# Two matmuls instead of three per input in the up projections, the first projection taken four tiles wide and two inputs at a time, and a new table of turns

## The chip, the cores and the metric

The kernel runs on one core of a Trainium2 chip. The metric is the device time of one execution in microseconds (us), as the median of several runs. Its engines are TensorE (PE in the profile, with its weight loads as PEld), VectorE (DVE), ScalarE (ACT), GpSimd (POOL, hardly used here) and SyncE (SP), whose queue issues most DMAs.

## The reference, cut to what matters

A token sequence of 256 tokens (272 with 16 meta tokens ahead) of width 1024 runs through four layers, each with residual and RMS norm, in float32:

```python
x = first_block(x, ...)     # multi-head latent attention (8 heads), then a gated linear recurrence
for layer in range(2):      # second_block
    h = _rmsnorm(x, a_norm_attn[i]); z = h @ a_w_in[i]          # or the block-sparse layer's own
    x = x + jnp.concatenate([o_self, o_mem], axis=-1) @ a_w_out[i]
    x = x + _sq_relu_mlp(_rmsnorm(x, a_norm_mlp[i]), a_w_up[i], a_w_down[i])   # 1024 -> 4096 -> 1024
return _rmsnorm(x, final_norm)
```

The change touches how three of its products are carried out: the first one of the first block (`a_in`, 1024 wide to 14 tiles of 128 columns), `_sq_relu_mlp`'s first product (`up`, 32 tiles in each of the two layers) and, in its order alone, the output projection (`out2`) of the first attention layer.

## The kernel before

Every product in full precision is done with numbers split in two: `hi` is the value rounded to the TensorE's fast float format (fp32r), `lo` is the rest. An input tile of 128 features times a weight tile of 128x128 takes three matmuls into the same bank (`three`): hi x hi, operand_lo x weights_hi, operand_hi x weights_lo. Operands lie as `[features, tokens]`, so a matmul streams 256 or 272 token columns past a loaded weight tile.

The weights come as a stream of 252 units (`weight_units`) of 1024 columns, mostly 8 inputs times one output tile, so 24 matmuls. SP loads unit v into one of five raw buffers; ScalarE copies it to `weights_hi` (`split_weights`), VectorE subtracts and rounds to `weights_lo`, in six buffers each; TensorE projects. A load waits until VectorE has done the split five units back, and ScalarE's split until TensorE has done the unit six back.

What each engine does between the splits is an order written out beforehand: `timetable` gives every step a time (in units of the stream) and sorts. TensorE's times are formulas; ScalarE's and VectorE's stand in the table `TIMES`, one number for each step in the order in which the program names them. At equal readiness nothing is reordered: each engine works its list from first to last.

The start. `FIRST_WEIGHTS` cuts units 0 and 1 (four inputs times two tiles each) in five pieces of 256 or 512 columns. `FIRST_TILES` loads the eight input tiles in five DMAs. ScalarE and VectorE go through the eight inputs (`input_a`: the operand's hi and lo), with the pieces' splits between them, then split units 2, 3 and 4 with the squares of the inputs between and behind them (`squares_a`, `add_square`). TensorE does units 0 and 1 input by input (`tile_by_inputs`), then units 2 and 3. The sum of the squares then goes through TensorE (`mean`, L983), ScalarE (`root`, L1235), VectorE (`rstd`, L1750) and TensorE again (`spread`, L1043), and ScalarE writes it as rows (`row`); `mean` stands behind unit 3 on TensorE and `spread` behind unit 4.

The attention heads of the first layer follow within units 15 to 24; VectorE masks, normalizes and splits between its weight splits.

The first attention layer (`in2`, layer 0) has six `diff` heads. `SLOTS_0` says behind which unit each head's scores, turns and values stand on TensorE. A head's scores go to banks 3 and 4 and are read out by VectorE (L2133). Heads 4 and 5 both have their scores behind unit 85. Its output projection, `out2`, takes units of four inputs times two tiles (`half_inputs`), output tile by output tile; units 92 to 95 take the second four inputs, of which the last two come from the last heads (`sub_turn`, L1172, then ScalarE's hi and VectorE's lo).

The up projections are units 96 to 127 and their like, mixed with `down` units. Two up tiles share one bank (columns 0:256 and 256:512), three banks take turns, so six tiles are under way. After a pair VectorE reads the bank with relu and the row of the norm (`relu`, L1692), ScalarE squares it (L1204) and makes the hi (L1192), VectorE the lo.

## Time and profile before

| what | us |
|---|---|
| median of 3 runs (819.57 to 819.78) | 819.76 |
| the profiled execution, its own time | 819.86 |
| its span, first to last instruction | 818.1 |
| TensorE busy | 804.5 (98%) |
| VectorE busy | 582.0 (71%) |
| ScalarE busy | 531.8 (65%) |

The span and the time of the profiled execution differ by 1.76 us; the execution lies 0.1 us over the median. A matmul's row has a length that includes its way through the array, and the rows overlap, so the rate is read from the starts. Each line number in a row is a line of the kernel; most helpers record many operations under one line (L1192 is ScalarE's copy, L1686 VectorE's two-tensor operation, L1692 its scalar-and-two-tensor operation).

### The profile page before, as it was taken

How to read it: one execution, taken by the hardware profiler on the slowest of the kernel's cores; microseconds unless marked ns; L12 is line 12 of the kernel's file. 1: busy time of each engine (PE TensorE's matmuls, PEld its weight loads, DVE VectorE, ACT ScalarE, POOL GpSimd, SP SyncE). 2: the span in 40 equal slices, each digit the busy share in tenths (PEclk: the TensorE clock that was granted, in tenths of full speed). 3: DMA queues.
4: the chain of work that ended last, by engine and by line, in shares of the span. 5: the costliest groups of instructions: out<-in, count | busy, mean ns of one | idle time of the engine just before them, and what ended most of it. 6: DMA issues, size and time to landing. Idle time of an engine off the chain costs nothing.

```text
span 818.1 us, 15677 instructions
## 1 busy us (share of the span) xinstructions
PE 804.5 (98%) x6360; PEld 772.2 (94%) x6360; DVE 582.0 (71%) x1073; ACT 531.8 (65%) x977; POOL 0.2 (0%) x4
## 2 busy tenths in 40 slices
PE   8999999999999999999999999999999999999997
...
GB/s 322 185 87 155 104 107 213 172 206 178 184 207 136 124 154 178 106 258 171 205 191 181 181 150 159 155 180 129 130 104 181 205 182 260 184 197 182 186 100 51
DMA packets 39960, 137.90 MB, mean 169 GB/s; under 512 B 4560, under 2 KB 5328, under 8 KB 39888
## 3 DMA queue, kind: packets, MB, share of 16 engines
...
HBM read 135.83 MB, written 1.05 MB: 167 GB/s over the span
## 4 chain that ended last, share of the span: by engine, by line
PE 84%; DVE 11%; ACT 2%; issue 1%; DMA 1%; ACTq 0%; DVEq 0%
PE bank L777 21%; PE bank L779 21%; PE bank L778 21%; PE bank L782 5%; PE bank L784 5%; PE bank L783 5%; DVE weights_lo L1686 3%; PE bank L1114 2%; DVE temp L1686 1%; DVE temp L1689 1%; DMA weights_raw<-stream_dram 1%; DVE operand_lo L1686 1%; DVE operand_lo L1692 1%; DVE temp L1892 1%; ACT weights_hi L1192 1%
## 5 line engine op out<-in xcount | busy, mean ns | idle before, releaser
L777 PE MATMUL bank<-operand_hi,weights_hi 128*128 128x256 f32 (+1 forms) x1604 | 458.4, 286 | 2.2 <-DVE weights_lo L1686 1.4
L779 PE MATMUL bank<-operand_hi,weights_lo 128*128 128x256 f32 (+1 forms) x1604 | 454.2, 283 | 0.0
L778 PE MATMUL bank<-operand_lo,weights_hi 128*128 128x256 f32 (+1 forms) x1604 | 454.0, 283 | 0.0
L1192 ACT ACTIVATE weights_hi<-weights_raw 128x1024 fp32r<-128x1024 f32 (+3 forms) x255 | 260.3, 1040 | 158.8 <-PE bank L779 97.9
L1686 DVE TENSOR_TENSOR weights_lo<-weights_raw,weights_hi 128x1024 fp32r<-128x1024 f32 (+3 forms) x255 | 300.1, 1201 | 84.5 <-ACT weights_hi L1192 84.0
L777 PEld LDWEIGHTS bank<-operand_hi,weights_hi 128*128 128x128 f32 x1604 | 303.4, 189 | 8.1 <-issue 4.5
L779 PEld LDWEIGHTS bank<-operand_hi,weights_lo 128*128 128x128 f32 x1604 | 303.8, 189 | 0.0
L778 PEld LDWEIGHTS bank<-operand_lo,weights_hi 128*128 128x128 f32 x1604 | 302.5, 189 | 0.0
L782 PE MATMUL bank<-weights_hi,operand_hi 128*128 128x512 f32 (+1 forms) x300 | 97.5, 325 | 0.0
L784 PE MATMUL bank<-weights_hi,operand_lo 128*128 128x512 f32 (+1 forms) x300 | 96.7, 322 | 0.0
L783 PE MATMUL bank<-weights_lo,operand_hi 128*128 128x512 f32 (+1 forms) x300 | 96.4, 321 | 0.0
L782 PEld LDWEIGHTS bank<-weights_hi,operand_hi 128*128 128x128 f32 x300 | 56.5, 188 | 5.7 <-issue 0.7
L784 PEld LDWEIGHTS bank<-weights_hi,operand_lo 128*128 128x128 f32 x300 | 56.4, 188 | 4.9
L783 PEld LDWEIGHTS bank<-weights_lo,operand_hi 128*128 128x128 f32 x300 | 56.5, 188 | 4.7
L1686 DVE TENSOR_TENSOR operand_lo<-temp,operand_hi 128x512 fp32r<-128x512 f32 (+2 forms) x48 | 28.2, 601 | 34.2 <-ACT operand_hi L1192 34.2
L1692 DVE SCALAR_TENSOR_TENSOR temp<-bank,rows 128x512 f32<-128x512 f32 x32 | 21.8, 687 | 24.9 <-PE bank L779 22.2
L1192 ACT ACTIVATE operand_hi<-residual,vectors 128x256 fp32r<-128x256 f32 (+1 forms) x48 | 22.5, 505 | 21.6 <-DVE residual L1686 21.4
L1192 ACT ACTIVATE operand_hi<-temp 128x512 fp32r<-128x512 f32 (+2 forms) x48 | 26.7, 560 | 5.1 <-DVE temp L1692 3.1
L1498 ACT ACTIVATE temp<-temp,softmax_stats 128x128 f32<-128x128 f32 (+1 forms) x48 | 21.2, 445 | 7.8 <-DVE softmax_stats L2133 7.8
L1692 DVE SCALAR_TENSOR_TENSOR operand_lo<-residual,vectors,operand_hi 128x256 fp32r<-128x256 f32 (+1 forms) x48 | 21.5, 487 | 5.8 <-ACT operand_hi L1192 5.7
L1686 DVE TENSOR_TENSOR residual<-residual,bank 128x512 f32<-128x512 f32 (+1 forms) x24 | 14.5, 603 | 15.2 <-PE bank L779 14.9
L1204 ACT ACTIVATE temp<-temp 128x512 f32<-128x512 f32 x32 | 19.8, 618 | 7.8 <-DVE temp L1692 7.8
...
## 6 DMA issues: line engine op xcount, KB each, us to landing
...
```

The lines of the kernel that those rows point to most:

```text
L777: e.matmul(to, w_h, x_h, start=start, stop=False, skip_group_check=True)
L778: e.matmul(to, w_h, x_l, start=False, stop=False, skip_group_check=True)
L779: return e.matmul(to, w_l, x_h, start=False, stop=stop, skip_group_check=True)
L782: e.matmul(to, x_h, w_h, start=start, stop=False, skip_group_check=True)
L783: e.matmul(to, x_h, w_l, start=False, stop=False, skip_group_check=True)
L784: return e.matmul(to, x_l, w_h, start=False, stop=stop, skip_group_check=True)
L1114: mm = e.matmul(bank[b][:, at:at + nk], qt[p0:p0 + DH, q0:q0 + nq], kt[p0:p0 + DH, 0:nk], start=True, stop=True, skip_group_check=True)
L1192: return e.activation(to, of, ACT.Copy, bias=0.0, **scale)
L1204: return e.activation(to, of, ACT.Square, bias=0.0, scale=scale)
L1498: e.activation(prob[:, at:at + nk], src, ACT.Exp, bias=st[:, 4 * j:4 * j + 1], scale=-1.0, accum_out=st[:, 4 * j + 1:4 * j + 2]).then_inc( ...
L1686: return e.tensor_tensor(to, a, b, op)
L1692: return e.scalar_tensor_tensor(to, a, s, b, op0, op1)
```

## The change

1. **Up projections.** hi and lo of an operand now lie in one tensor, `operand[:, 0]` and `operand[:, 1]`. `two_sums` streams both past `weights_hi` in one matmul of 2x256 columns, into both halves of a bank, and the hi alone past `weights_lo` into the first half. So each tile has a bank of its own, still of three. ScalarE copies the second half into `temp` (`second_sums`), VectorE adds the first half to it (`add_up`), and that frees the bank; `relu` now reads `temp`.
2. **The first projection.** The first four tiles are taken together, in four units of two inputs times four tiles, cut in nine pieces. The weight pieces and the inputs are loaded by turns, one piece first, and the squares stand between the pieces.
3. **Order.** `TIMES` has new numbers throughout; the read-outs of units 1 and 2 are no longer held back behind the first norm's row (`hold`), those of 3 and 4 still are; head 5 of the first attention layer has its scores and turns one unit later; `out2`'s second half units in that layer go input by input over both tiles.

The core of the diff; of `TIMES` one line stands for all:

```diff
-FIRST_WEIGHTS = [(0, 0, 256), (0, 256, 256), (0, 512, 512), (1, 0, 512), (1, 512, 512)]
+FIRST_WEIGHTS = [(0, 0, 256), (0, 256, 256), (0, 512, 512), (1, 0, 512), (1, 512, 512), (2, 0, 512), (2, 512, 512),
+                 (3, 0, 512), (3, 512, 512)]
+FIRST_UNITS = 4
 FIRST_TILES = [(0, 1), (1, 1), (2, 2), (4, 2), (6, 2)]
...
-    halves("a_in", 0, 0)
-    rows_of("a_in", 0, range(2, 11))
+    units.extend(Unit("a_in", 0, k0, 2, 0, 4) for k0 in range(0, 8, 2))
+    rows_of("a_in", 0, range(4, 11))
...
-SLOTS_0 = ((7, 9, 11), (8, 10, 12), (13, 15, 18), (14, 16, 19), (17, 19, 20), (17, 19, 21))
+SLOTS_0 = ((7, 9, 11), (8, 10, 12), (13, 15, 18), (14, 16, 19), (17, 19, 20), (18, 20, 21))
...
-    ("scalar", "root"): (7.5, 13.12, 12.75, 33.2, 38.33, 72.5, 99.5, 165.5, 192.5),
...
+    ("scalar", "root"): (6.5, 12.5, 12.67, 33.4, 35.67, 71.5, 101.5, 163.75, 193.67),
...
-    hold(a + 5.06, range(a + 1, a + 5))
+    hold(a + 5.06, range(a + 3, a + 5))
...
+        if w.kind == "up" and w.k0 + w.nk == 8:
+            scalar("second_sums", v)
+            vector("add_up", v)
...
-        op_hi = [sb(f"operand_hi{i}", [P, DT, T1], F32R) for i in range(3)]
-        op_lo = [sb(f"operand_lo{i}", [P, DT, T1], F32R) for i in range(3)]
+
+        operands = [sb(f"operand{i}", [P, 2, DT, T1], F32R) for i in range(3)]
+        op_hi, op_lo = ([o[:, part] for o in operands] for part in range(2))
...
+            def two_sums(b, w_h, w_l, x, start, stop):
+
+
+                e.matmul(pair(bank[b][:, 0:2 * SEQ]), w_h, x, start=start, stop=False, skip_group_check=True)
+                return e.matmul(bank[b][:, 0:SEQ], w_l, x[:, 0], start=False, stop=stop, skip_group_check=True)
...
+                turns = [(j, k) for j in range(2) for k in range(4)]
+                if w.kind == "out2" and w.layer == 0 and w.k0:
+                    turns.sort(key=lambda jk: jk[1])
+                for j, k in turns:
...
+            def up_tiles(v):
+
+                w = UNITS[v]
+                x = operands[OPERAND["up", w.layer]]
+                pe.wait_ge("weights_lo", v)
+                for j, b in enumerate(bank_of(v)):
+                    if w.k0 == 0:
+                        take(b)
+                    for k in range(w.nk):
+                        wait_input(v, w.k0 + k)
+                        w_h, w_l = weights(v, k, j)
+                        i = two_sums(b, w_h, w_l, x[:, :, w.k0 + k, 0:SEQ], w.k0 + k == 0, w.k0 + k == 7)
...
+            def second_sums(v):
+                w = UNITS[v]
+                for m, b in zip(range(w.m0, w.m0 + w.nm), bank_of(v)):
+                    if m > 5:
+                        act.wait_ge("hidden", w.layer, m - 6)
+                    else:
+                        act.wait_ge("total", f"mlp_{w.layer}")
+                    act.wait_ge("sum", "up", w.layer, m)
+                    copy(up_sum(m), bank[b][:, SEQ:2 * SEQ], scale=1.0).then_inc(
+                        *done("second_sums", ("second_sum", w.layer, m)))
...
+            act.wait_ge("cleared")
+            split_weights(*FIRST_WEIGHTS[0], piece=0)
             for k in range(DT):
                 input_a(k)
-                for i in [(0,), (1,), (2,), (), (3,), (), (4,), ()][k]:
-                    v, a, size = FIRST_WEIGHTS[i]
-                    split_weights(v, a, size, piece=i)
-            act.wait_ge("cleared")
-            split_weights(2)
-            for k in range(DT):
+                split_weights(*FIRST_WEIGHTS[k + 1], piece=k + 1)
+                if k > 3:
+                    squares_a(k - 4)
+            split_weights(FIRST_UNITS)
+            for k in range(4, DT):
                 squares_a(k)
-                if k in (3, 6):
-                    split_weights(2 + k // 3)
...
+            def add_up(v):
+
+                w = UNITS[v]
+                for m, b in zip(range(w.m0, w.m0 + w.nm), bank_of(v)):
+                    dve.wait_ge("second_sum", w.layer, m)
+                    t = up_sum(m)
+                    tt(t, t, bank[b][:, 0:SEQ], ALU.add).then_inc(*done("added_up", ("evacuated", "up", w.layer, m)))
...
-                stt(pair(temp[2 + m // 2 % 3][:, 0:512]), pair(bank[bank_of(v)[0]][:, 0:512]), 0.0,
-                    R2.unsqueeze(1).to_broadcast([P, 2, SEQ]), ALU.max, ALU.mult).then_inc(
-                    *done("hidden", ("relu", w.layer, m), ("evacuated", "up", w.layer, m + 1)))
+                for k in (m, m + 1):
+                    dve.wait_ge("evacuated", "up", w.layer, k)
+                t = pair(temp[2 + m // 2 % 3][:, 0:512])
+                stt(t, t, 0.0, R2.unsqueeze(1).to_broadcast([P, 2, SEQ]), ALU.max, ALU.mult).then_inc(
...
+            load_piece(0)
+            load_tiles(0)
+            load_tiles(1)
+            load_piece(3)
+            load_tiles(2)
+            load_piece(5)
+            load_tiles(3)
+            load_piece(7)
+            load_tiles(4)
+            load_piece(8)
+            load_weights(FIRST_UNITS)
...
```

How the change stands on the engines, at three places. First ScalarE at the start, from the second input on (`operand`: an input's hi; `weights_hi`: a piece's; L1204 and L1261 are squares). Before:

```order
L1192 ACTIVATE operand_hi0<-residual,vectors 128x272 [waits x_landed1]
L1192 ACTIVATE weights_hi0<-weights_raw0 128x256 [waits first_weights_landed1]
L1192 ACTIVATE operand_hi0<-residual,vectors 128x272 [waits x_landed2]
L1192 ACTIVATE weights_hi0<-weights_raw0 128x512 [waits first_weights_landed2]
L1192 ACTIVATE operand_hi0<-residual,vectors 128x272
L1192 ACTIVATE operand_hi0<-residual,vectors 128x272 [waits x_landed3]
L1192 ACTIVATE weights_hi1<-weights_raw1 128x512 [waits first_weights_landed3]
L1192 ACTIVATE operand_hi0<-residual,vectors 128x272
L1192 ACTIVATE operand_hi0<-residual,vectors 128x272 [waits x_landed4]
L1192 ACTIVATE weights_hi1<-weights_raw1 128x512 [waits first_weights_landed4]
L1192 ACTIVATE operand_hi0<-residual,vectors 128x272
L1192 ACTIVATE weights_hi2<-weights_raw2 128x1024 [waits weights_landed2,statistics]
```

Now:

```order
L1249 ACTIVATE operand0<-residual,vectors 128x272 [waits x_landed1]
L1249 ACTIVATE weights_hi0<-weights_raw0 128x512 [waits first_weights_landed2]
L1249 ACTIVATE operand0<-residual,vectors 128x272 [waits x_landed2]
L1249 ACTIVATE weights_hi1<-weights_raw1 128x512 [waits first_weights_landed3]
L1249 ACTIVATE operand0<-residual,vectors 128x272
L1249 ACTIVATE weights_hi1<-weights_raw1 128x512 [waits first_weights_landed4]
L1249 ACTIVATE operand0<-residual,vectors 128x272 [waits x_landed3]
L1249 ACTIVATE weights_hi2<-weights_raw2 128x512 [waits first_weights_landed5]
L1261 ACTIVATE temp0<-residual 128x272
L1249 ACTIVATE operand0<-residual,vectors 128x272
L1249 ACTIVATE weights_hi2<-weights_raw2 128x512 [waits first_weights_landed6]
L1261 ACTIVATE temp1<-residual 128x272
```

Where a piece of 512 columns came with every second input, one comes with each, and the squares begin behind the fifth input's instead of behind a whole unit's split.

Second, TensorE in the up projection, a tile of eight inputs. Before (the first two inputs of the third tile):

```order
L777 MATMUL bank6<-operand_hi0,weights_hi2 128x256 [waits weights_lo]
L778 MATMUL bank6<-operand_lo0,weights_hi2 128x256
L779 MATMUL bank6<-operand_hi0,weights_lo2 128x256
L777 MATMUL bank6<-operand_hi0,weights_hi2 128x256
L778 MATMUL bank6<-operand_lo0,weights_hi2 128x256
L779 MATMUL bank6<-operand_hi0,weights_lo2 128x256
```

Now (the first three inputs of the fourth tile, whose bank the first tile had):

```order
L803 MATMUL bank5<-operand0,weights_hi3 128x512 [waits added_up,weights_lo]
L804 MATMUL bank5<-operand0,weights_lo3 128x256
L803 MATMUL bank5<-operand0,weights_hi3 128x512
L804 MATMUL bank5<-operand0,weights_lo3 128x256
L803 MATMUL bank5<-operand0,weights_hi3 128x512
L804 MATMUL bank5<-operand0,weights_lo3 128x256
```

Three matmuls for an input became two, one of them over 512 columns, and a wait for `added_up` (VectorE's `add_up`) stands ahead of each tile from the fourth on.

Third, TensorE at the scores of heads 4 and 5 (bank3, bank4 from `arena`) behind unit 85. Before:

```order
L784 MATMUL bank2<-weights_hi1,operand_lo0 128x256
L1114 MATMUL bank3<-arena 128x128 [waits rotated,masked]
L1114 MATMUL bank3<-arena 128x256
L1114 MATMUL bank4<-arena 128x128 [waits masked]
L1114 MATMUL bank4<-arena 128x256
L1114 MATMUL bank3<-arena 128x128 [waits masked]
L1114 MATMUL bank3<-arena 128x256
L1114 MATMUL bank4<-arena 128x128 [waits masked]
L1114 MATMUL bank4<-arena 128x256
L782 MATMUL bank2<-weights_hi2,operand_hi0 128x256 [waits values_read,weights_lo]
```

Now:

```order
L809 MATMUL bank2<-weights_hi1,operand0 128x256
L1171 MATMUL bank3<-arena 128x128 [waits rotated,masked]
L1171 MATMUL bank3<-arena 128x256
L1171 MATMUL bank4<-arena 128x128 [waits masked]
L1171 MATMUL bank4<-arena 128x256
L807 MATMUL bank2<-weights_hi2,operand0 128x256 [waits values_read,weights_lo]
```

The second four, for head 5, moved behind unit 86; the wait on `masked` (VectorE's reading of the banks) stands there now.

## Rows read from the trace of the kernel before

**Rows 1.** The page: busy time by engine.

```profile
PE 804.5 (98%) x6360; PEld 772.2 (94%) x6360; DVE 582.0 (71%) x1073; ACT 531.8 (65%) x977; POOL 0.2 (0%) x4
```

**Rows 2.** Busy time by stretch: stretch, length, engines (count), PE clock, DMA, GB/s.

```profile
34.30:109.00 74.70, 73.51 (x573) 69.81 (x572) 72.31 (x235) 55.72 (x149) 0.00 (x0) 1.00 0.33 108
109.00:242.00 133.00, 132.84 (x1091) 132.29 (x1090) 119.14 (x197) 105.05 (x174) 0.00 (x0) 1.00 0.60 194
344.00:478.00 134.00, 134.00 (x1135) 134.00 (x1135) 76.12 (x80) 68.12 (x80) 0.00 (x0) 1.00 0.59 189
```

**Rows 3.** Waits of PE, the whole run: for whom, us, times, longest.

```profile
PE bank L777 <- DVE weights_lo L1686: 1.4, 3, 0.9
...
PE bank L1043 <- DVE cols L1750: 1.2, 1, 1.2
```

**Rows 4.** Timeline of PE: the first and last start of two unbroken runs.

```profile
395.56 0.28 PE L777 MATMUL bank<-operand_hi,weights_hi 128*128 128x256 f32 x1
...
494.96 0.28 PE L777 MATMUL bank<-operand_hi,weights_hi 128*128 128x256 f32 x1
...
789.99 0.40 PE L782 MATMUL bank<-weights_hi,operand_hi 128*128 128x512 f32 x1
...
802.31 0.40 PE L784 MATMUL bank<-weights_hi,operand_lo 128*128 128x512 f32 x1
```

**Rows 5.** Timeline of the start: first input's hi, first matmul, two weight pieces.

```profile
3.29 0.52 ACT L1192 ACTIVATE operand_hi<-residual,vectors 128x272 fp32r<-128x272 f32 x1
...
5.43 0.74 PE L777 MATMUL bank<-operand_hi,weights_hi 128*128 128x272 f32 x1
...
5.93 0.42 ACT L1192 ACTIVATE weights_hi<-weights_raw 128x256 fp32r<-128x256 f32 x1 [0.60 <-DMA weights_raw<-stream_dram]
...
7.51 0.63 ACT L1192 ACTIVATE weights_hi<-weights_raw 128x512 fp32r<-128x512 f32 x1 [0.74 <-DMA weights_raw<-stream_dram]
...
8.92 0.39 PE L777 MATMUL bank<-operand_hi,weights_hi 128*128 128x272 f32 x1 [0.91 <-DVE weights_lo L1686]
```

**Rows 6.** DVE's groups of the first 20.8 us: busy, mean ns.

```profile
L1692 DVE SCALAR_TENSOR_TENSOR operand_lo<-residual,vectors,operand_hi 128x272 fp32r<-128x272 f32 x8 | 3.8, 498 | 1.5 <-ACT operand_hi L1192 1.5
...
L1686 DVE TENSOR_TENSOR temp<-temp 128x272 f32<-128x272 f32 x7 | 3.1, 439 | 0.3
L1686 DVE TENSOR_TENSOR weights_lo<-weights_raw,weights_hi 128x512 fp32r<-128x512 f32 x3 | 2.1, 689 | 1.4 <-ACT weights_hi L1192 1.4
```

**Rows 7.** Timeline of DVE at the first norm.

```profile
21.27 3.49 DVE L1686 TENSOR_TENSOR weights_lo<-weights_raw,weights_hi 128x1024 fp32r<-128x1024 f32 x3
...
25.59 0.17 DVE L1750 RECIPROCAL cols<-cols 128x3 f32<-128x3 f32 x1
```

**Rows 8.** Timeline of PE at the same place.

```profile
20.76 0.83 PE L983 MATMUL bank<-constants,temp 128*128 128x1 f32 x6 [0.16 <-DVE temp L1686]
...
25.90 0.56 PE L1043 MATMUL bank<-constants,cols 16*128 16x16 f32 x3 [1.18 <-DVE cols L1750]
```

**Rows 9.** Timeline of PE: scores of heads 4 and 5, and unit 86.

```profile
308.22 1.47 PE L1114 MATMUL bank<-arena 64*128 64x128 f32 x8 [0.83 <-DVE softmax_stats L2133]
309.63 0.39 PE L782 MATMUL bank<-weights_hi,operand_hi 128*128 128x256 f32 x1
```

**Rows 10.** Timeline of PE in unit 92, the last inputs of out2.

```profile
333.08 0.39 PE L777 MATMUL bank<-operand_hi,weights_hi 128*128 128x256 f32 x1 [0.86 <-DVE operand_lo L1692]
```

**Rows 11.** ACT's groups from 344 to 401 us: busy, mean ns.

```profile
L1192 ACT ACTIVATE weights_hi<-weights_raw 128x1024 fp32r<-128x1024 f32 x22 | 22.8, 1054 | 15.1 <-PE bank L779 14.4 <-DMA weights_raw<-stream_dram 0.8
...
L1192 ACT ACTIVATE rows<-bank 128x256 f32<-128x256 f32 x1 | 0.4, 384 | 1.0 <-PE bank L1043 1.0
```

**Rows 12.** DVE's groups from 344 to 401 us: busy, mean ns.

```profile
L1686 DVE TENSOR_TENSOR weights_lo<-weights_raw,weights_hi 128x1024 fp32r<-128x1024 f32 x23 | 27.4, 1222 | 9.6 <-ACT weights_hi L1192 9.6
L1692 DVE SCALAR_TENSOR_TENSOR temp<-bank,rows 128x512 f32<-128x512 f32 x8 | 5.4, 688 | 5.7 <-PE bank L779 5.6
...
L1686 DVE TENSOR_TENSOR temp<-temp 128x256 f32<-128x256 f32 x1 | 0.4, 426 | 0.0
```

248 lines of the change are left out of this document (129 added, 119 removed), and 44 rows, old and new, of the table TIMES.

## Prediction, made before the changed kernel ran

> **What bounds the kernel now.** I read the page first, then busy time by stretch, the waits of TensorE, and the timelines around its few gaps. The page [rows 1] shows TensorE busy 98% of the span and VectorE 71%. Since matmul rows overlap, I take the rate from starts. In the up and down projections of 256 columns, 840 matmuls start between 395.56 and 494.96 us, so 99.40/840 = 118.3 ns each; near the end 54 matmuls of 512 columns start from 789.99 to 802.31, 12.32/53 = 232.5 ns each [rows 4]. Twice the columns cost 1.965 times the time: a matmul costs nearly its columns, and 4.1 ns of fixed cost. From 344 to 478 us TensorE never pauses, while VectorE is busy 76 of 134 us and ScalarE 68 [rows 2]. So three things can move the end: TensorE's columns, its waits, and in one stretch VectorE. That stretch is 34.3 to 109 us, the heads of the first layer: VectorE is busy 72.3 of 74.7 us (97%), TensorE 73.5 [rows 2]. Named waits of TensorE are few: 1.4 us for weights, nearly all at the start, 1.2 for the first norm's reciprocal [rows 3], 0.83 for a bank's reading [rows 9] and 0.86 for an operand [rows 10].
>
> **The up projections' matmuls.** 64 tiles times 8 inputs = 512 groups. Each was 3 x 118.3 = 354.9 ns; now 232.5 + 118.3 = 350.8. Saved: 4.1 ns x 512 = **2.1 us**, all on TensorE's unbroken stretch. The columns are the same, 768; one weight load of three goes, but it lay under the matmuls. The moving operand is now two runs of 256 columns, 2176 numbers apart in a partition; no row shows such a read. If each run cost the fixed part again the gain is 0; if the wide matmul ran at the rate of [rows 4], 2.1. I take 2.1, since 512 columns in a row are the nearest row.
>
> The Trainium skill (TensorE: Matmul & The Clock Gate, section Back-to-back issue gap) gives an isolated matmul's gap as the columns over 2.4 GHz plus about 2.5 ns. By it a merged pair would save 2.5 ns and the whole 1.3 us; its 109 ns for 256 columns is less than the 118.3 that the rows show, so the rows decide.
>
> **What the up projections add elsewhere.** 64 copies on ScalarE, at 384 ns (a 128x256 read from a bank [rows 11]) = 24.6 us, and 64 adds on VectorE, at 426 ns [rows 12] = 27.3 us, less what relu gains by reading `temp` (nothing assumed). From 344 to 478 us some 30 tiles lie, so ScalarE goes from 68 to about 80 of 134 us and VectorE from 76 to about 89 [rows 2]. Both fit. The new wait: a tile's bank is needed again two tiles after its sum, 2 x 24 x 0.118 = 5.7 us later. The copy can stand behind a split (1.05), the add behind a split and a relu (1.22 + 0.69), so typically 0.38 + 1.05 + 0.43 + 1.91 = 3.8 us: it fits with 1.9 to spare [rows 11, 12]. Behind a waiting copy on ScalarE the next split is queued, and behind the add on VectorE the next weights_lo; both run some units ahead. I cost this at **0**, with 0 to +6 as bounds (0.1 us for each tile if it does not fit).
>
> **The start.** (a) First matmul. Before, the first input's hi starts at 3.29 and the first matmul at 5.43 [rows 5]. Now piece 0 comes first on SP and the first input second, about 1 us later, but its weight split is then done: hi 4.3, lo 4.9, matmul about 5.45. Equal. (b) TensorE then has 96 matmuls of 272 columns; by the rates of [rows 4] one takes 118.3 x 272/256 = 0.125, so 12.0 us, and about 0.7 more while it runs at the lower clock. Before, ScalarE's queue brought 256 KB by 5.93 and 512 KB by 7.51 [rows 5]; piece 2 now ends at 384 KB, about 6.7, so its lo is done near 8.1, against 8.92 for TensorE's wait before [rows 5]. The third input lies behind two pieces more on SP. With about 0.5 us of wait for each of the two TensorE ends the four tiles near 19.2 (before: the norm's matmul at 20.76 [rows 8] stood right behind them). (c) But that matmul waits for the squares. VectorE's list up to the last add is 8 inputs x 0.50, 2 short pieces x 0.43, 7 of 512 columns x 0.69, one whole split 1.22 and 7 adds x 0.44 [rows 6, 12] = 14.0 us by the rows' lengths, about 13.1 since neighbouring rows overlap. It runs from 3.7 on; with 3.3 us of waits for landings ([rows 6] name 3.2 before, with fewer pieces) it ends at 20.1. So TensorE waits about 1 us there, and the norm's matmul comes at about 20.2 instead of 20.76: **0.5** gained. (d) The spread matmul at 25.90 waited 1.18 us for VectorE's reciprocal at 25.59, which stood behind three splits (21.27 to 24.76) and small work [rows 7, 8]. In the new order it stands behind two splits, and ScalarE's root behind two. It comes at about 23.7, before unit 4 ends. **1.3** gained on TensorE.
>
> So TensorE enters the heads 1.8 us earlier, VectorE only about 0.5 to 1.0. The heads are VectorE's: 97% busy [rows 2], and the sum of its durations up to the last head is the same in both orders, by the lengths of before (95.3 and 95.1 us). What is kept at 109 us is VectorE's lead plus what it no longer idles of its 2.4 us. Ends: 0.3 and 3.0. I take **1.5**.
>
> **The scores of heads 4 and 5.** They stood in a row; the second four waited 0.83 us for VectorE to read the banks, and unit 86 started 1.41 us after them, against about 0.95 for the eight rows themselves [rows 9]. Behind unit 86 both waits go: 0.83 + 0.45 = **1.3** (bounds 0 and 1.5). Next late would be head 5's turn, now one unit after its scores' unit; softmax has 5.7 us for it as for the other heads.
>
> **out2.** In unit 92 TensorE waited 0.86 us, until 333.08, after six matmuls (k = 4, 5 of one tile) [rows 10]. Now twelve come first: 6 x 0.118 = 0.7 us more work ahead. Gain **0.6** (0 to 0.9).
>
> **The rest of the table.** ScalarE gets four more table loads and other turns; VectorE's splits of units 19 to 21 stand 11 to 13 us of its work later in its list. From 109 to 242 us VectorE is 90% busy [rows 2], so a few late steps can cost there. I take 0, bounds -1.5 and +3.
>
> **The sum.** 2.1 + 1.5 + 1.3 + 0.6 = 5.5 us. The profiled execution's own time was 819.86 (span 818.1), 0.1 above the median; I take it from the median: 819.76 - 5.5 = **814.3 us**.
>
> **The rivals.** A. *VectorE keeps the start and the table gives back.* For it: 97% in the heads. Only 2.1 and about 1.2 from the later places stay: 816.5 (815.8 to 818.0). B. *The table gains more*: nearly all remaining waits go and VectorE's idle time too: 5.5 + 2.5 = 8, 811.8. C. *The wide matmul gains nothing or costs*: two runs of 256 are read as two. The rest stands: 816.4; if each also costs another 4 ns, 818.5. D. *Slower: banks in the up projections.* Before, a pair's bank had 11 us to be read, now 5.7, and the way leads through two queues. It decides if ScalarE's and VectorE's queues together hold the read back by more than 5.7 us: one more split ahead on each does that (3.8 + 1.05 + 1.22 = 6.1), 0.5 us for each such tile. If 20 of 64 tiles meet it, that is +10 and 824. Against it: the order puts the copies close behind their sums. E. *The change does not do what it says*, for instance the wait of rows 9 or 10 only moves behind the next unit: part of A.
>
> **Chances.** Forecast 0.50 (812.3 to 815.8); A 0.22; B 0.10; C 0.08; D and other losses 0.10. The range 811.6 to 818.0 takes in the forecast, A, most of B and half of C. A measurement of this kernel tells about 0.2% (1.6 us) from no change, so faster means under 818.1: 0.84; same 0.08; slower 0.08.
>
> **What would show it.** 2x256-column matmuls starting 232 ns before the next one, and units of up 2.81 us long instead of 2.84; in the timeline of TensorE no gap ahead of up tiles; norm matmul near 20.2, spread without a wait; VectorE as full as before up to 107; no gap between the scores of heads 4 and 5; unit 92's gap 0.2 or 0.3. Wrong would be a wait of L803 (the wide matmul) on VectorE's adds, a rate of 237 ns, or new waits for weights between 57 and 109 us, where three splits come late.

## The result, and the profile after

The changed kernel takes 818.26 us (median of 14 runs, 817.54 to 819.57), the one before 819.77 us in runs beside it. The ratio is 0.9982, with a 95% interval of 0.9974 to 0.9990. Its profiled execution took 818.07 us (span 816.3), that of before 819.86 (span 818.1). So the change gains 1.5 us by the medians and 1.8 by the profiled executions, where 5.5 were forecast; 818.26 lies 0.26 us above the range, and the gain is just below what was called faster.

Where the 1.8 us come from is read from the start of each unit of weights on TensorE, in the two timelines (the first matmul that names the unit's weights). Fourteen of the 252 units are enough:

| unit (first matmul) | before, us | after, us | after minus before | since the row above |
|---|---|---|---|---|
| 0, first tiles | 5.43 | 5.48 | +0.05 | |
| 5, behind the first norm | 26.22 | 24.42 | -1.80 | -1.85 |
| 15, before the first head | 57.33 | 55.54 | -1.79 | 0.0 |
| 18 | 71.03 | 70.35 | -0.68 | +1.1 |
| 21 | 88.15 | 88.30 | +0.15 | +0.8 |
| 25, behind the heads | 112.07 | 112.77 | +0.70 | +0.55 |
| 50, last gates | 188.72 | 190.24 | +1.52 | +0.8 |
| 60, first of b_out | 217.28 | 220.24 | +2.96 | +1.4 |
| 85 | 303.46 | 306.69 | +3.23 | +0.3 |
| 89, behind heads 4 and 5 | 321.23 | 323.43 | +2.20 | -1.0 |
| 93, behind unit 92 | 335.31 | 336.79 | +1.48 | -0.7 |
| 160, layer 0 done | 526.20 | 526.12 | -0.08 | -1.6 |
| 188, second up | 629.63 | 629.11 | -0.52 | -0.4 |
| 244, near the end | 789.99 | 788.13 | -1.86 | -1.3 |

The waits of TensorE in after, over the whole run (for whom, us in total, times, longest), answer to [rows 3]:

```profile
PE bank L796 <- DVE weights_lo L1752: 1.4, 3, 0.9
PE bank L796 <- DVE operand L1752: 1.4, 2, 1.2
PE bank L1150 <- DVE operand L1752: 1.4, 3, 0.6
...
PE bank L796 <- ACT arena L1455: 0.6, 1, 0.6
PE bank L807 <- DVE silu_gates L1752: 0.4, 1, 0.4
PE bank L796 <- DVE queries_lo L1752: 0.4, 1, 0.4
```

The wait for the reciprocal of the first norm (1.2 in [rows 3]) is gone. New are one of 1.2 us for an operand and one of 0.6 for ScalarE's reading of a bank; in the heads the named waits of L1150 are 1.4 us, where before has 1.1 at the same step (L1093). Busy time by stretch in after (stretch, length, PE, PEld, DVE, ACT, POOL, clock, DMA share, GB/s), against [rows 2]:

```profile
34.30:109.00 74.70, 72.16 (x555) 67.77 (x555) 71.64 (x240) 53.73 (x147) 0.00 (x0) 1.00 0.32 107
109.00:242.00 133.00, 130.79 (x1067) 129.64 (x1066) 116.19 (x192) 109.67 (x175) 0.00 (x0) 1.00 0.58 191
344.00:478.00 134.00, 134.00 (x899) 123.40 (x898) 86.92 (x113) 76.20 (x112) 0.00 (x0) 1.00 0.53 183
```

In the heads TensorE has lost 1.35 us of busy time against before, and from 109 to 242 us 2.05. From 344 to 478 us it is as full as before, with ScalarE at 76 (68 before) and VectorE at 87 (76), and its row of weight loads, full before, has 10.6 us free. The start in after, in the timeline of TensorE, answers to [rows 5, 8]:

```profile
5.48 0.69 PE L796 MATMUL bank<-operand,weights_hi 128*128 128x272 f32 x1
...
20.17 0.83 PE L1040 MATMUL bank<-constants,temp 128*128 128x1 f32 x6 [0.21 <-DVE temp L1752]
...
24.07 0.59 PE L1100 MATMUL bank<-constants,cols 16*128 16x16 f32 x3
24.42 0.37 PE L796 MATMUL bank<-operand,weights_hi 128*128 128x272 f32 x1
```

The first matmul, the mean at 20.17 and a spread that waits for nobody stand where the forecast put them. The wide and the narrow matmul of the up projections, timeline of TensorE:

```profile
345.21 0.39 PE L803 MATMUL bank<-operand,weights_hi 128*128 128x512 f32 x1
345.44 0.28 PE L804 MATMUL bank<-operand,weights_lo 128*128 128x256 f32 x1
345.56 0.40 PE L803 MATMUL bank<-operand,weights_hi 128*128 128x512 f32 x1
```

Over 135 matmuls of the up units from 416 to 438.3 us (111 pairs of the two forms) the wide one is followed after 230.8 ns, the narrow one after 118.0: 348.8 ns for each group of weights, where it was 354.9. At unit 92, against [rows 10], and behind the scores of head 4, against [rows 9]:

```profile
310.80 0.35 PE L807 MATMUL bank<-weights_hi,operand 128*128 128x256 f32 x1 [0.16 <-ACT arena L1249]
...
335.27 0.39 PE L796 MATMUL bank<-operand,weights_hi 128*128 128x256 f32 x1 [0.18 <-DVE operand L1758]
```

### The profile page after: what moved, and what is told of

It reads as the page before. It is cut to its first block, busy times and chain, and to the rows that moved or that the text cites. A ratio compares the mean times of both kernels' runs of the same rounds, so it can differ in the third digit from the quotient of the medians.

```text
span 816.3 us, 14812 instructions
## 1 busy us (share of the span) xinstructions
PE 802.2 (98%) x5848; PEld 746.9 (91%) x5848; DVE 601.8 (74%) x1139; ACT 552.7 (68%) x1047; POOL 0.2 (0%) x4
## 4 chain that ended last, share of the span: by engine, by line
PE 81%; DVE 11%; ACT 5%; issue 2%; DMA 1%; SPq 0%; DVEq 0%; ACTq 0%
PE bank L803 14%; PE bank L796 13%; PE bank L798 13%; PE bank L797 13%; PE bank L804 7%; PE bank L807 5%; PE bank L809 5%; PE bank L808 5%; DVE weights_lo L1752 2%; PE bank L1171 1%; DVE temp L1752 1%; ACT weights_hi L1249 1%; DVE operand L1752 1%; ACT operand L1249 1%; DVE temp L1755 1%
## 5 line engine op out<-in xcount | busy, mean ns | idle before, releaser
L796 PE MATMUL bank<-operand,weights_hi 128*128 128x256 f32 (+1 forms) x1092 | 314.2, 288 | 4.0 <-DVE weights_lo L1752 1.4
L798 PE MATMUL bank<-operand,weights_lo 128*128 128x256 f32 (+1 forms) x1092 | 309.6, 284 | 0.0
L797 PE MATMUL bank<-operand,weights_hi 128*128 128x256 f32 (+1 forms) x1092 | 309.5, 283 | 0.0
L796 PEld LDWEIGHTS bank<-operand,weights_hi 128*128 128x128 f32 x1092 | 206.3, 189 | 10.7 <-issue 6.3
L798 PEld LDWEIGHTS bank<-operand,weights_lo 128*128 128x128 f32 x1092 | 206.5, 189 | 0.0
L797 PEld LDWEIGHTS bank<-operand,weights_hi 128*128 128x128 f32 x1092 | 205.9, 189 | 0.0
L803 PE MATMUL bank<-operand,weights_hi 128*128 128x512 f32 x512 | 180.1, 394 | 0.0
L804 PE MATMUL bank<-operand,weights_lo 128*128 128x256 f32 x512 | 143.7, 281 | 0.0
L803 PEld LDWEIGHTS bank<-operand,weights_hi 128*128 128x128 f32 x512 | 96.2, 188 | 21.3
L807 PE MATMUL bank<-weights_hi,operand 128*128 128x512 f32 (+1 forms) x300 | 97.8, 326 | 0.9 <-DVE silu_gates L1752 0.4
L809 PE MATMUL bank<-weights_hi,operand 128*128 128x512 f32 (+1 forms) x300 | 96.7, 322 | 0.0
L808 PE MATMUL bank<-weights_lo,operand 128*128 128x512 f32 (+1 forms) x300 | 96.4, 321 | 0.0
L804 PEld LDWEIGHTS bank<-operand,weights_lo 128*128 128x128 f32 x512 | 96.4, 188 | 0.0
L807 PEld LDWEIGHTS bank<-weights_hi,operand 128*128 128x128 f32 x300 | 56.5, 188 | 7.7 <-issue 1.8
L809 PEld LDWEIGHTS bank<-weights_hi,operand 128*128 128x128 f32 x300 | 56.4, 188 | 4.8
L808 PEld LDWEIGHTS bank<-weights_lo,operand 128*128 128x128 f32 x300 | 56.5, 188 | 4.7
```

The costliest lines, as they stand in the source:

```text
L796: e.matmul(to, w_h, x_h, start=start, stop=False, skip_group_check=True)
L797: e.matmul(to, w_h, x_l, start=False, stop=False, skip_group_check=True)
L798: return e.matmul(to, w_l, x_h, start=False, stop=stop, skip_group_check=True)
L803: e.matmul(pair(bank[b][:, 0:2 * SEQ]), w_h, x, start=start, stop=False, skip_group_check=True)
L804: return e.matmul(bank[b][:, 0:SEQ], w_l, x[:, 0], start=False, stop=stop, skip_group_check=True)
L807: e.matmul(to, x_h, w_h, start=start, stop=False, skip_group_check=True)
```

## Experiments

Two theories stood against each other for the heads. V: VectorE sets their pace, so only its own lead counts. T: the order of the steps makes the waits. For the stretch from 186 to 228 us the theory, S, was that ScalarE's list sets the pace. Unit starts are read from each run's timeline as in the table above. All ratios are against the kernel before, in runs beside it. The start differs from execution to execution: unit 5 starts at 24.14 to 24.95 us in 14 traces with the new start (25.82 in small_gates, whose clock fell there), and at 26.22 and 25.76 us in the two with the old one. So a stretch is judged by the difference of two starts in one trace.

### The merged matmul taken apart (up_three)

```diff
-                e.matmul(pair(bank[b][:, 0:2 * SEQ]), w_h, x, start=start, stop=False, skip_group_check=True)
+                e.matmul(bank[b][:, 0:SEQ], w_h, x[:, 0], start=start, stop=False, skip_group_check=True)
+                e.matmul(bank[b][:, SEQ:2 * SEQ], w_h, x[:, 1], start=False, stop=False, skip_group_check=True)
```

> The kernel after, with the matmul of 512 columns in the up projections given as two of 256 (the low part of the operand into the bank's second half); copies, adds, order and all else stay. By the prediction's term (4.1 ns for each of 512 groups) it is 2.1 us slower than after: 820.4 us. By the lengths of the up units in the trace of after, which are 0.045 to 0.047 us shorter than before in each of 64, it is about 3.0 us slower: 821.3 us, up units 2.84 us long. A rival: the units are shorter for another reason (fewer things beside them), and the time stays at 818.3 us.

Measured: 821.47 us (ratio 1.0021, 1.0012 to 1.0030), 3.2 us slower than after. The three matmuls follow one another after 116.7, 119.0 and 119.3 ns, 355.0 together. So the whole gain of the up projections is the merging, and it is 355.0 - 348.8 = 6.2 ns for each of 512 groups, 3.1 us. The copies and adds that stay in this run cost nothing beside it.

### The heads: before's order, and work added to or taken from VectorE

First, 135 values of the table between 12.8 and 29.9 put back to those of before (heads_old_order); one row of it:

```diff
-    ("vector", "mla_mask"): (18.1, 18.5, 18.9, 20.29, 21.25, 21.58, 24.17, 24.39),
+    ("vector", "mla_mask"): (19.5, 20.67, 21.08, 21.4, 21.6, 21.84, 24.67, 25.13),
```

> The kernel after, with the steps of ScalarE and VectorE whose times lie between 12.8 and 29.9 in both tables put back to the times of before (135 of them). TensorE enters unit 5 1.8 us earlier than before and has lost that by unit 21. Theory V (VectorE is full in the heads, whatever the order, and only its own lead counts): unit 24 still starts at 109.2 +- 0.3 us and the whole takes 818.0 to 818.6 us. Theory T (the new order makes the waits at 66.4, 84.0, 87.7 and 111.4 us): unit 24 starts near 107.3 us, and the whole takes 816.3 us.

Measured: 819.31 us (0.9997, 0.9988 to 1.0006); unit 24 at 109.94 us, unit 25 at 113.07. Before's order keeps nothing of the lead either. It loses 1.5 us already between units 10 and 12, where the two orders are joined (6.8 us from start to start, 5.3 in before), and 1.6 us more between units 16 and 18, with a wait of 1.4 us for a head's queries. So this run alone does not settle it.

Second, one more instruction on VectorE ahead of split 13 (vector_extra):

```diff
+            def extra():
+                e.tensor_reduce(spare[:], const[:, 0:1024], AX_X, ALU.add)
...
+STEPS["vector"].insert(STEPS["vector"].index(("split_weights", 13)), ("extra",))
```

> The kernel after, with one more instruction on VectorE ahead of its split of unit 13 (a sum over 1024 columns of the constants, 1.0 to 1.2 us by the length of other instructions of 1024 columns), which nobody reads. Theory V (VectorE sets the pace of the heads): unit 24 starts later by the whole of it, at 110.2 to 110.4 us, and most of it stays in the end: 819.1 to 819.4 us. Theory T (the order of the steps sets the waits, and VectorE has idle time between them): unit 24 moves by 0.0 to 0.4 us, the whole takes 818.3 to 818.7 us.

Measured: 819.35 us (0.9996, 0.9987 to 1.0005); the instruction took 1.22 us, unit 12 started 1.11 us later than in after, unit 25 1.15 us later. Of these, 0.28 us were there at unit 5 already, ahead of the instruction, so it cost 0.83 us at unit 12 and 0.87 at unit 25, and 1.1 us by the medians. Most of it was paid, at once, and the heads behind it absorbed nothing. That speaks for V.

Third, the opposite: 21 small instructions of VectorE taken out of the heads (small_later):

```diff
-    ("vector", "small"): (6.33, 7.75, 9.33, 18.2, 33.33, 15.25),
+    ("vector", "small"): (6.33, 31.5, 34.3, 36.3, 38.9, 15.25),
```

> The kernel after, with four small steps of VectorE (the series of the gates' scale: 21 instructions of 0.2 us between 26.9 and 65.2 us, and five at 138.6) put behind splits 31, 34, 36 and 38. Theory V (VectorE sets the pace of the heads, so that work taken out of its list there comes off the time): 4.2 us less in its list ahead of the last head, of which TensorE can take what it waits for between 33 and 112 us, 3 to 3.9 us; unit 25 starts at 109.0 to 109.8 us and the whole takes 814.5 to 815.3 us. Theory T (the order of the head's own steps makes the waits): unit 25 at 112.3 to 112.8 us, 818.0 to 818.3 us.

Measured: 821.32 us (1.0017, 1.0007 to 1.0027). Unit 25 at 113.18 us, 0.41 later than in after; as unit 5 had started 0.41 later in this execution, the heads took exactly as long. The 4.2 us of work came off VectorE's list and gained nothing. VectorE idled in its place, in its timeline (start, us, operation, idle before and for whom):

```profile
34.26 0.44 DVE L1719 TENSOR_TENSOR silu_gates<-bank,rows 128x272 f32<-128x272 f32 x1 [1.73 <-PE bank L765]
...
66.82 0.44 DVE L1719 TENSOR_TENSOR queries_lo<-bank,queries_hi 128x272 fp32r<-128x272 f32 x1 [1.20 <-ACT queries_hi L1216]
```

At 34 us it waits for TensorE's tile, at 67 us for ScalarE's copy of the queries: the small steps had filled these waits. So V as I had it, VectorE's sum of work over the whole stretch, falls. Later in this run the moved work did harm: TensorE waited 3.3 us at unit 50, and its clock fell behind that wait (below).

Fourth, the copy at 67 us made earlier (queries_early), and the small step that stood inside the first head's softmax moved away:

```diff
-    ("vector", "small"): (6.33, 7.75, 9.33, 18.2, 33.33, 15.25),
+    ("vector", "small"): (6.33, 7.75, 9.33, 46.1, 46.2, 15.25),
```

and in ScalarE's row "evacuate" the value of unit 16 from 20.5 to 18.95.

> The kernel after, with three steps moved: ScalarE's copy of the queries of unit 16 from behind splits 19 and 20 (1.8 us) to behind the first head's exponentials, and VectorE's third and fourth small step (eight instructions of 0.2 us that stood inside the first head's softmax at 63.6 us, and five at 138.6) to behind split 46. In after, VectorE has no idle time from the first head's softmax (65.1 us) to 112 us. Theory V, narrowed (from there on VectorE's list sets the pace; before it, TensorE and ScalarE do): VectorE makes the queries' low part 1.3 to 1.6 us earlier, the wait of 0.37 us at 66.4 goes, unit 25 starts 1.0 to 1.5 us earlier than in after, at 111.3 to 111.8 us, and the whole takes 816.8 to 817.3 us. Theory T (each head's chain through three engines sets the pace, whatever VectorE's list holds): unit 25 within 0.4 us of after, 817.9 to 818.3 us.

Measured: 818.94 us (0.9987, 0.9979 to 0.9996). The low part of the queries starts at 64.84 us instead of 66.58, unit 18 gained 0.6 (0.9 with the 0.3 that unit 5 was early), and unit 19 gave all of it back: VectorE now waits one step later.

```profile
64.84 0.77 DVE L1719 TENSOR_TENSOR queries_lo<-bank,queries_hi 128x272 fp32r<-128x272 f32 x2
...
67.65 0.01 DVE L1849 LOAD_MASK_SELECT temp<-temp  x1 [1.36 <-ACT temp L1216]
```

Unit 25 minus unit 5 is 88.34 us, in after 88.35. Fifth, the later part. This kernel leaves out three quarters or two thirds of VectorE's splits of units 19 to 25 (short_splits):

```diff
+                if 19 <= v <= 25:
+                    size = 256
```

> The kernel after, leaving out part of VectorE's splits of units 19 to 25: only the first 256 columns of each low part are computed, so the results are not the reference's. VectorE's list between 74 and 112 us is shorter by 6 x 0.86 + 0.57 = 5.7 us. Theory V: TensorE's waits of that stretch (0.45, 0.70, 0.52, 0.79, 0.53 and 0.35 us by the starts, 3.3 in sum) go, or nearly: unit 25 starts at 109.4 to 110.4 us instead of 112.77. Theory T: they stay, unit 25 at 112.4 to 112.8 us.

Measured: 816.09 us in a single execution; unit 25 at 110.14 us, 2.6 us earlier than in after. Some 5.3 us left VectorE's list (an estimate from the lengths in the traces: six splits of 1.22 us and one of 0.95 became 0.42 each). Of these TensorE took 2.6, and VectorE idled more. Its waits from 74 to 112 us, none in after, are these:

```profile
DVE operand L1752 <- ACT operand L1249: 1.3, 2, 1.0
DVE meta_values L1758 <- ACT meta_values L1249: 0.5, 1, 0.5
DVE temp L1758 <- PE bank L1153: 0.5, 1, 0.5
DVE weights_lo L1752 <- ACT weights_hi L1249: 0.4, 1, 0.4
```

So in this stretch V holds, up to where the heads' chains through ScalarE and TensorE are next, which is not far behind: the four waits together are 2.7 us, half of what was taken out.

### The new start alone, in the order of before (start_alone)

The edit is the change's hunks for the first projection, its pieces, its loads and its squares, put into the kernel before. The lines that say most:

```diff
-    halves("a_in", 0, 0)
-    rows_of("a_in", 0, range(2, 11))
+    units.extend(Unit("a_in", 0, k0, 2, 0, 4) for k0 in range(0, 8, 2))
+    rows_of("a_in", 0, range(4, 11))
```

> The kernel before with the new start alone (the first four output tiles two inputs at a time, nine pieces, squares between them, and the steps ahead of unit 9 at the places that go with it); everything behind stands in the order of before. TensorE should reach unit 5 1.8 us earlier than in before, as in after. Theory V (the heads take VectorE's own time, and its lead is 0.2 to 0.3 us): unit 25 starts at 111.8 to 112.1 us (before: 112.07) and the whole takes 819.4 to 819.8 us. Theory T (the order of after's table gives the lead away, the one of before would have kept it): unit 25 at 110.3 to 110.9 us and 818.2 to 818.6 us, which is the 1.5 us of the prediction.

Measured: 820.69 us (1.0007, 0.9998 to 1.0016). Unit 5 starts at 24.75 us, 1.46 earlier than in before; 0.89 are given back at unit 8, 0.30 at unit 9, and at unit 12 nothing is left (49.19 against 49.09). Unit 25: 112.25 against 112.07. So the lead of the start is lost here too. After's table keeps it until unit 15 and loses it in the heads, this kernel loses it ahead of them, where the new start joins the old order; what before's order would make of a lead that does reach the heads, the run does not show. It shows that VectorE has none to keep: its split of unit 17 begins at 61.38 us, in before at 61.21. The profiled execution, 821.77 us, is the slowest of this kernel's eleven; it ends later than before's because of 1.1 us more at unit 49 and 0.6 at unit 206, whose cause is open.

### From 186 to 228 us: two waits, and what stands behind them

The wait of 0.65 us at unit 50 is for ScalarE's sigmoids, that of 1.21 us at unit 60 for the first tile's y. First, only the late steps moved (two_waits): in the rows of ScalarE y_b of tile 0 from 61.6 to 59.25 and the sigmoids of unit 48 from 52.5 to 52.1, in VectorE's

```diff
-    ("vector", "y_b_rest"): (61.25, 58.67, 58.5, 59.8, 62.2, 62.4, 62.6, 62.8),
+    ("vector", "y_b_rest"): (58.9, 58.67, 58.5, 59.8, 62.2, 62.4, 62.6, 62.8),
```

> The kernel after, with three steps moved in the order: the first tile's y of b_out (ScalarE's copy from behind split 61 to ahead of split 60, VectorE's rest from behind split 61 to ahead of split 59) and the sigmoids of unit 48 ahead of the first square root. If the waits of 1.21 us at 218.75 and 0.65 us at 189.31 come from these three places alone, both go and the whole takes 816.4 us. A rival: other steps behind them are as late, since ScalarE and VectorE have lost time themselves; then unit 60 still starts over 0.8 us late and the whole takes 817.5 to 818.3 us.

Measured: 819.93 us (0.9998, 0.9989 to 1.0006), slower than after. Both waits went (0.8 and 1.4 us earlier by the starts), and unit 62 waited 1.95 us for the fifth tile's y. Behind that wait TensorE's clock fell. Busy time by stretch in two_waits; the clock is the third number from the end:

```profile
218.00:224.00 6.00, 6.00 (x52) 5.97 (x51) 5.97 (x10) 5.96 (x8) 0.00 (x0) 1.00 0.55 178
224.00:226.00 2.00, 0.45 (x4) 0.24 (x3) 2.00 (x5) 2.00 (x6) 0.00 (x0) 1.00 0.00 0
226.00:228.00 2.00, 1.61 (x11) 1.64 (x12) 2.00 (x5) 2.00 (x3) 0.00 (x0) 0.80 0.38 113
228.00:230.00 2.00, 2.00 (x11) 2.00 (x11) 1.52 (x2) 0.80 (x2) 0.00 (x0) 0.50 0.67 201
230.00:232.00 2.00, 2.00 (x16) 2.00 (x16) 0.97 (x2) 0.66 (x2) 0.00 (x0) 0.84 0.89 309
```

From 228 to 230 us it is at 0.50, which is 1.2 GHz, and 11 matmuls start where 17 do at full speed (2 us over 0.118). By the starts, unit 63 comes 1.6 us late for that alone. The fall is not in every execution of this kernel: three of the eleven took 818.27 to 818.54 us, with a mean clock of 0.999 or 1.0 over the run, the other eight 819.5 to 820.5 us with 0.996 to 0.998. Those three are as fast as after: the new wait at unit 62 took back what the two old ones had cost, and the 1.7 us by which the median is slower than after go with the clock.

Next, 84 values between 45 and 68.9 back to those of before (gates_old_order); one row:

```diff
-    ("scalar", "silu_gates"): (56.5, 61.8),
+    ("scalar", "silu_gates"): (57.5, 62.5),
```

> The kernel after, with the steps of ScalarE and VectorE whose times lie between 45 and 68.9 in both tables (the gates, scans and y of the second block, 84 that differ) put back to the times of before. Theory S: from 186 to 228 us ScalarE sets the pace (41.3 of 42 us busy in after, 41.7 in two_waits), and the new order has 8 table loads of 1.28 us there against 6; with the old order both waits of TensorE (0.65 and 1.21 us, units 50 and 60) go and nothing takes their place: unit 68 at 240.8 us, the whole 816.1 us. A rival: what was lost ahead of 186 us is what makes both late, and a new wait takes their place as in two_waits: 817.5 to 819 us.

Measured: 820.09 us (1.0002, 0.9994 to 1.0011). The wait at 60 went and the named one at 50, but a new one of 2.16 us stands inside unit 48, at the seam of the two orders, and the clock is at 0.51 from 188 to 190 us. The old positions were right for what stood ahead of them in the old table, and not for this one. The same edit with the small steps later (small_gates, 821.82 us, 1.0025, 1.0016 to 1.0034) had a wait of 3.0 us at that place.

> The kernel after with both edits (the small steps later, the gates' steps in the old order). If each stage is bound by its own engine the gains add: 3 to 3.9 us in the heads and 2.2 us from 186 to 228 us, 812.2 to 813.1 us. If TensorE, coming earlier out of the heads, meets ScalarE's list of 186 to 228 us unmoved, the first gain is given back there: 815 to 816 us.

Third, ScalarE's table loads themselves. From 186 to 228 us, its groups of table loads in after (line, count, us in total, ns of one, idle before):

```profile
L1472 ACT ACT_TABLE_LOAD x3 | 3.8, 1283 | 0.1
L1455 ACT ACT_TABLE_LOAD x2 | 2.6, 1283 | 0.0
L1478 ACT ACT_TABLE_LOAD x2 | 2.6, 1283 | 0.0
L1464 ACT ACT_TABLE_LOAD x1 | 1.3, 1283 | 0.0
```

and in before:

```profile
L1421 ACT ACT_TABLE_LOAD x2 | 2.6, 1283 | 0.0
L1398 ACT ACT_TABLE_LOAD x1 | 1.3, 1283 | 0.0
L1408 ACT ACT_TABLE_LOAD x1 | 1.3, 1283 | 0.0
L1415 ACT ACT_TABLE_LOAD x1 | 1.3, 1283 | 0.0
```

That is eight against five in these 42 us (a sixth of before stands at 183.9). Busy time in the same stretch, of before and then of after:

```profile
186.00:228.00 42.00, 42.00 (x356) 42.00 (x355) 39.02 (x59) 40.14 (x63) 0.00 (x0) 1.00 0.60 192
```

```profile
186.00:228.00 42.00, 40.14 (x336) 39.79 (x335) 37.88 (x58) 41.27 (x61) 0.00 (x0) 1.00 0.52 176
```

ScalarE is busy 40.14 us in before and 41.27 in after. The new table has a square root (L1472) on its own ahead of the sigmoids, and sigmoids (L1455) between silu and square root. gates_loads puts the sigmoids of units 48 and 50 in a row and both square roots behind them; the first tile's y stays early as in two_waits:

```diff
-    ("scalar", "inputs_root"): (52.25, 57.67, 61.4, 61.2),
+    ("scalar", "inputs_root"): (53.5, 53.6, 61.4, 61.2),
```

with "evacuate" of units 48 and 50 from 52.5 and 57.33 to 52.2 and 53.33.

> The kernel after, with six steps of the second block moved so that ScalarE has two table loads fewer (both first square roots side by side behind the sigmoids of units 48 and 50, and these in a row), and the first tile's y for b_out earlier, as in two_waits. Theory S (from 186 to 228 us ScalarE's list sets the pace, 8 table loads of 1.28 us against 6 in before): two loads less are 2.6 us, so the waits at units 50 and 60 (0.8 and 1.4 us by the starts of the units) go and none comes at unit 62; unit 68 at 240.8 us, the whole 816.1 us. A rival (the chain from the gates through scan and y sets the time of the last inputs of b_out, whatever ScalarE's list holds): a new wait at unit 62 or 63, and 817.5 us or more; where that wait is near 2 us, TensorE's clock falls to half behind it for some microseconds, as in two_waits, and the time is 819 us or more.

Measured: 817.35 us (0.9971, 0.9961 to 0.9981), 0.9 us faster than after. The waits at units 50 and 60 are gone, and one is left, at unit 62:

```profile
225.41 0.36 PE L763 MATMUL bank<-operand,weights_hi 128*128 128x256 f32 x1 [1.07 <-DVE operand L1719]
```

With two table loads less that wait is 1.07 us instead of the 1.95 of two_waits, and the clock stays up. S as I had it foresaw 816.1 us and no wait at unit 62, so ScalarE's list is only part of what sets the pace here. With the edits of queries_early beside it nothing more is gained (both_orders, 817.33 us, 0.9969, 0.9958 to 0.9980), as queries_early alone had shown.

> The kernel after with the edits of queries_early and of gates_loads. By V and S the gains add: 1.0 to 1.5 and 2.2 us, 814.6 to 815.1 us. If TensorE's earlier arrival only lengthens its wait for ScalarE in the gates, only the larger of the two stays: 816 us.

What the wait at unit 62 hangs on took two more runs. gates_y4 moves ScalarE's copy of the fifth tile's y ahead of split 63:

```diff
-    ("scalar", "y_b"): (59.25, 59.5, 59.33, 59.83, 63.5, 64.5, 64.75, 64.25),
+    ("scalar", "y_b"): (59.25, 59.5, 59.33, 59.83, 62.5, 64.5, 64.75, 64.25),
```

> The kernel of gates_loads with one step more moved: ScalarE's copy of the fifth tile's y for b_out from behind split 63 to ahead of it (0.95 us earlier in its list). If the wait of 1.1 us at unit 62 is for this copy in ScalarE's list, it shrinks to 0.2 or 0.3 us and the whole takes 816.4 to 816.6 us. If it is the chain from the last gates through the scan (VectorE's y comes no earlier), nothing changes: 817.3 us.

Measured: 818.19 us (0.9976, 0.9965 to 0.9987). The wait at unit 62 is as long as before, ScalarE idles 1.23 us ahead of the copy, and unit 63 comes 0.6 us later, since its split now stands behind. gates_vector fills the 3.65 us in which VectorE idles ahead of its split 54 with four of its own steps that stood later:

```diff
-    ("vector", "inputs"): (46.67, 46.33, 58.17, 57.11),
+    ("vector", "inputs"): (46.67, 46.33, 53.4, 53.2),
...
-    ("vector", "inputs_mult"): (54.33, 57.22, 61.17, 61.08),
+    ("vector", "inputs_mult"): (53.6, 53.7, 61.17, 61.08),
```

> The kernel of gates_loads with four more steps moved, all VectorE's: two products of the later inputs and the first two products behind the square roots go ahead of its split of unit 54, where gates_loads has VectorE idle for 3.65 us (193.5 to 197.2 us); from there to 225.3 us it has no idle time. If VectorE's list sets the time of the fifth tile's y (the wait of 1.07 us at unit 62 is for its low part), 2.1 to 2.8 us of that list are done earlier, the wait goes, and the whole takes 816.1 to 816.4 us. If the time comes from ScalarE's list (idle there 2.8 us in sum) or from the last gates' matmuls, the wait stays: 817.3 us.

Measured: 816.47 us (median of 5, 815.68 to 817.43; ratio 0.9956, 0.9943 to 0.9970). TensorE has no named wait from 180 to 235 us, the step at unit 62 (1.2 us by the starts) is gone, and this kernel is 1.8 us faster than after and 3.3 faster than before.

```profile
186.00:228.00 42.00, 41.85 (x352) 41.71 (x351) 39.87 (x60) 39.83 (x60) 0.00 (x0) 1.00 0.54 179
```

That is busy time from 186 to 228 us in it; in after TensorE has 40.14 us in this stretch, with VectorE at 37.88 and ScalarE at 41.27.

### The scores and out2 in the kernel before (slots_out2)

```diff
-SLOTS_0 = ((7, 9, 11), (8, 10, 12), (13, 15, 18), (14, 16, 19), (17, 19, 20), (17, 19, 21))
+SLOTS_0 = ((7, 9, 11), (8, 10, 12), (13, 15, 18), (14, 16, 19), (17, 19, 20), (18, 20, 21))
```

and the second half of out2 by inputs, as in the change.

> The kernel before with two parts of the change alone: the scores of heads 4 and 5 no longer in a row (the last slots 18, 20, 21), and the second half of out2 by inputs. The prediction has 1.3 us for the one and 0.6 for the other: 817.9 us, unit 86 about 2.1 us earlier and unit 87 about 0.9 later than that, unit 93 0.6 us earlier. By what the trace of after shows at these places (1.0 and 0.7) it is 818.1 us. A rival: the steps of ScalarE and VectorE were placed for the old slots (head 5's turned copy behind the next root), and head 5's turn or values come late: the gain of the first is below 0.5 us and the time 818.6 to 819.8 us.

Measured: 821.64 us (1.0025, 1.0015 to 1.0035), 1.8 us slower than before. out2 gave its 0.7 us at unit 93, as in after. The scores with before's table cost: from unit 85 to 89 TensorE has three waits of about 1 us, for whom they are this view of its waits from 300 to 340 us says:

```profile
PE bank L782 <- DVE weights_lo L1688: 1.2, 1, 1.2
PE bank L782 <- ACT arena L1194: 1.2, 1, 1.2
PE bank L1127 <- DVE operand_lo L1694: 1.0, 1, 1.0
```

The 1.0 us that after gains at this place belongs to the slot and the new table together, not to the slot.

## Why the prediction was wrong

Term by term, in us gained on TensorE:

| term | forecast | measured | read from |
|---|---|---|---|
| merged matmul | 2.1 | 2.9 to 3.2 | unit starts; up_three |
| copies and adds, banks | 0 | 0 | no wait of L803; up_three |
| start, at unit 5 | 1.8 | 1.8 | unit 5 |
| of it kept behind the heads | 1.5 | -0.7 | unit 25 |
| rest of the table | 0 | -2.5 + 0.4 | units 25 to 85, 160 to 188 |
| scores of heads 4 and 5 | 1.3 | 1.0 | units 85 to 89 |
| out2 | 0.6 | 0.7 | unit 93 |
| sum | 5.5 | 1.8 | |

**The step that failed most** is "I take 1.5", for what the heads keep of the start, with 0.3 as its lower end, and in it the sentence "VectorE only about 0.5 to 1.0", for how much earlier VectorE enters them. The lead of TensorE was there (24.42 against 26.22), and it was lost to the last 0.1 and 0.7 more. I had read 97% of VectorE's time in [rows 2] as its pace. The runs show something narrower. Work added ahead of split 13 costs most of its length, 0.9 of 1.2 us. Work taken out where it fills a wait gains nothing (4.2 us out, 0 gained); an earlier copy moves a wait by one step (0.6 won and 0.6 lost); late in the heads 2.6 of 5.3 us come through. A full engine may be full of work that was put where it had to wait. The right reading would have been its lead. VectorE's splits of units 17 and 18 begin at 61.05 us in after and at 61.21 in before, where TensorE had entered unit 15 1.8 us ahead; in the timelines of VectorE, after and then before:

```profile
61.05 1.83 DVE L1752 TENSOR_TENSOR weights_lo<-weights_raw,weights_hi 128x768 fp32r<-128x768 f32 x2
```

```profile
61.21 2.96 DVE L1686 TENSOR_TENSOR weights_lo<-weights_raw,weights_hi 128x768 fp32r<-128x768 f32 x3
```

Even these 0.16 us are no lead, since the two orders have put different work ahead of that split. What VectorE has done by a given moment shows it: its busy time in three stretches, of before and then of after (stretch, length, VectorE, clock, DMA share, GB/s).

```profile
0.00:24.40 24.40, 18.05 (x34) 1.00 0.87 299
24.40:61.10 36.70, 34.97 (x92) 1.00 0.39 133
61.10:109.00 47.90, 46.06 (x176) 1.00 0.34 111
```

```profile
0.00:24.40 24.40, 17.80 (x37) 1.00 0.86 307
24.40:61.10 36.70, 34.76 (x89) 1.00 0.44 142
61.10:109.00 47.90, 45.86 (x178) 1.00 0.30 100
```

Up to the start of unit 25 VectorE is busy 102.1 us in both kernels, so it has the same work. At 24.4 us, where the new start ends for TensorE, after's VectorE is 0.25 us behind before's and not ahead, at 61.1 us it is 0.46 behind and at 109 us 0.67. That accounts for the 0.7 us. The rule of the prediction, that the heads keep VectorE's lead and what it no longer idles, fits these rows; the lead was not there, and VectorE idled a little more instead of less. From the start of VectorE's split 17 to that of unit 25 it is 51.7 us in 12 traces with after's table there, also in those where small steps were moved out, and 50.9 in before, slots_out2 and start_alone. Which single steps of the new start and the new order cost VectorE the 0.25, 0.2 and 0.2 us was not isolated.

**The second** is the rest of the table, taken at 0 with +3 as its bound. It cost 2.5 us by unit 85, within the bound, and I had the cause in hand and put no price on it: "ScalarE gets four more table loads". At 1.28 us each they are 5.1 us of ScalarE's list, and two of them fall between 180 and 232 us, where it hardly idles (8 loads against 6). I had looked at VectorE alone there, 90% busy. With two of the loads away, and the first tile's y earlier, 0.9 us came back, and with VectorE's idle time filled 1.8. From unit 25 to unit 85 gates_vector takes 0.6 us more than before, where after takes 2.5 more; 0.4 of the 0.6 stand at unit 49, and no run took them apart.

The Trainium skill (ScalarE: Activation LUTs, section Rules for kernel authors) says to group functions by table set and to do all of one set before switching. The runs agree: gates_loads does that for two of the sets, and is 0.9 us faster than after. The same page (section What ACT_TABLE_LOAD costs) has 1283 ns for the load, as here, and some 2.66 us for a switch with the drain; in after's trace ScalarE idles 0.01 us behind 21 of its 23 loads and up to 0.02 ahead of all but the first, so 1.28 us is the price that the runs show.

**The merged matmul** went the right way and was under-sized, beyond its upper bound of 2.1. The fixed part of 4.1 ns came from matmuls whose moving operand is the weights; here the wide one takes 230.8 ns, not 232.5, and a group saves 6.1 ns. The two runs of 256 columns in the operand cost nothing that can be seen. Rival C fell with it. The 2.5 ns of the Trainium skill (TensorE: Matmul & The Clock Gate, section Back-to-back issue gap), by which an estimate of the saving is 1.3 us, are further off still. Whether the free row of weight loads (123.4 of 134 us, full before) is the reason was not tried.

**The banks.** Rival D did not come. In the 46 tiles whose bank is needed again in the same row of up units, the add ends 0.9 to 5.2 us behind the sum, half of them within 2.6 (I had 3.8 as typical), and the bank is needed after 5.4 us or more (4.6 for the first tile of each layer). The least margin is 0.4 us, so the bound of 5.7 against 3.8 was nearer than I had it in the worst tile.

**The scores** gained 1.0 instead of 1.3, but for another reason than I gave: the slot alone, with before's table, loses. **out2** is right in place and size. **The start** was right in its marks on TensorE: first matmul 5.48 (5.45 forecast), mean 20.17 (20.2), spread 24.07 without a wait (23.7). The way there was not: the first four tiles were to end near 19.2, with about 1 us of wait ahead of the mean, and that wait was 0.21 us. And since unit 5 varies by some 0.8 us between executions, a measured 1.8 beside a forecast of 1.8 is in part luck.

So what came was rival A, VectorE keeps the start and the table gives back, with 0.22, and larger than its own range: I had it at 2.1 + 1.2 = 3.3 us gained with 818.0 as its end, and did not add a loss in the table to a loss in the heads.
